# Hybrid RWKV-7 trunk on one core: the blockwise triangular inverses with level 0 inside the level loop and one transposed block in four kept in its own partition half

### What does this kernel compute?

```python
def wkv7_scan(r, w, k, v, kk, a, s0):
    def step(S, inp):
        r_t, w_t, k_t, v_t, kk_t, a_t = inp
        s_kk = jnp.einsum('zbhvk,zbhk->zbhv', S, kk_t)
        S = (S * w_t[..., None, :] - s_kk[..., None] * (kk_t * a_t)[..., None, :]
             + v_t[..., :, None] * k_t[..., None, :])
        return S, jnp.einsum('zbhvk,zbhk->zbhv', S, r_t)
...
    s_fin, ys = lax.scan(step, s0, xs)
```

### Which lines change?

All of it lies in the even mixer's `heads`. Of the four transposed inverse blocks of a tile, that of (z, hh) = (0, 0) is now produced, kept and used in the partition half of its own block instead of the opposite half (`near_middle`, `near_turned`). The middle product that belongs to it is written into unused columns of the PSUM bank of another tile's correction, and VectorE copies it to `yw`; the other three are copied by ScalarE as before, 192 columns wide instead of 256. A correction of tile g and a middle product of tile m are issued interleaved as one round (`round_of`). Level 0 runs as the other levels, with a middle product of its own, so that the loop has 5 passes instead of 4 and `first_correct` is gone. VectorE's masked write of direction 1 is split in two. One chunk of `keys` moves from before level 0 into the loop; the leftovers of the previous pair are spread differently; ScalarE moves one block per tile at the corners; the final copies to `mat` are 6 instead of 10.

Lines that are left out are only removed ones, which stand in the kernel above.

```diff
--- before.py
+++ after.py
@@ -811,6 +811,9 @@
             slotN = lambda z, hh: (1 - z) * 2 * HD + hh * HD
             zbank = lambda g: (4, 6)[g % 2]
             mbank = lambda g: 2 + g % 2
+            far_bank = lambda g: (2, 3, 2, 3, 1)[g]
+            far_at = lambda g: P if g == NT - 1 else 0
+            near_at = 5 * HD
             CORNERS = ((0, 2, 0), (2, NT, 1))
             NZ = LEVELS * NT
             s0f = s0.rearrange("p z t n -> p (z t) n")
@@ -818,7 +821,7 @@
             halves = ((0, NS), (NS, T))
             Q, K, VV = 0, 1, 2
             QUERY_ENDS = (0, 3, NT)
-            TAIL = ((0, 1), (2, 3), (4, 5), (6,), (7,), ())
+            TAIL = ((0,), (1, 2), (3, 4), (5,), (6, 7), ())
             def cells_of(ap, j):
@@ -1005,44 +1008,59 @@
                             pe.wait_ge(sem(name), n).then_inc(sem(name), -n)
-                        def diagonal(ap, lo, hi):
-                            return ap[lo:hi, :, :, 0, lo:hi].rearrange("p z h n -> p (z h) n")
-                        def first_correct(g):
-                            zb = zbank(g)
+                        def far_middle(g, z, hh):
+                            at = far_at(g) + (z * 2 + hh) * HD
                             for k, (lo, hi) in enumerate(HALF):
                                 to, te = HALF[1 - k]
-                                pe.matmul(ps[to:te, zb, 0:4 * HD].rearrange("p (u n) -> p u n", u=4), eye64[lo:hi], diagonal(mat[:, g], lo, hi), start=True, stop=True)
...
+                                last = pe.matmul(ps[to:te, far_bank(g), at:at + HD], mat[lo:hi, g, z, hh, 0, lo:hi], inv(g, z, hh, lo, hi), start=True, stop=True)
+                            return last
+                        def near_middle(g, bank, at):
+                            for lo, hi in HALF:
+                                last = pe.matmul(ps[lo:hi, bank, at:at + HD], mat[lo:hi, g, 0, 0, 0, lo:hi], inv(g, 0, 0, lo, hi), start=True, stop=True)
+                            return last
+                        def straight(g, z, hh):
+                            for lo, hi in HALF:
+                                pe.matmul(ps[lo:hi, zbank(g), slotT(z, hh):slotT(z, hh) + HD], yw[lo:hi, g, z, hh], invT(g, z, hh, lo, hi), start=True, stop=True)
+                        def far_turned(g, z, hh, both):
+                            for k, (lo, hi) in enumerate(HALF):
+                                if both or k != z:
+                                    to, te = HALF[1 - k]
+                                    pe.matmul(ps[to:te, zbank(g) + 1, slotN(z, hh):slotN(z, hh) + HD], invT(g, z, hh, lo, hi), yw[lo:hi, g, z, hh], start=True, stop=True)
+                        def near_turned(g, both):
+                            for lo, hi in HALF if both else HALF[0:1]:
+                                last = pe.matmul(ps[lo:hi, zbank(g), 4 * HD:5 * HD], invT(g, 0, 0, lo, hi), yw[lo:hi, g, 0, 0], start=True, stop=True)
+                            return last
+                        def round_of(g, m, far_free, both=True):
+                            for z, hh in ((0, 1), (1, 0), (1, 1)):
+                                straight(g, z, hh)
+                                far_turned(g, z, hh, both)
+                            straight(g, 0, 0)
+                            if far_free:
+                                take("yw_copied", far_free)
+                            far_middle(m, 0, 1)
+                            near_middle(m, zbank(g), near_at)
+                            far_middle(m, 1, 0)
+                            near_turned(g, both).then_inc(sem("z_ready"), 1)
+                            far_middle(m, 1, 1).then_inc(sem("yw_ready"), 1)
+                        def last_correct(g):
+                            for z, hh in ((0, 1), (1, 0), (1, 1), (0, 0)):
+                                straight(g, z, hh)
+                                if z or hh:
+                                    far_turned(g, z, hh, False)
+                            near_turned(g, False).then_inc(sem("z_ready"), 1)
                         def corner_middle(g):
@@ -1058,87 +1076,77 @@
                             for hh in range(2):
                                 for z, (lo, hi) in enumerate(HALF):
                                     at = (g - first) * P + hh * HD
-                                    last = pe.matmul(ps[lo:hi, bank, at:at + HD], yw[lo:hi, g, 0, hh], invT(g, z, hh, lo, hi), start=True, stop=True)
+                                    block = yw[lo:hi, g, 1, 0] if z == 0 and hh == 0 else invT(g, z, hh, lo, hi)
+                                    last = pe.matmul(ps[lo:hi, bank, at:at + HD], yw[lo:hi, g, 0, hh], block, start=True, stop=True)
                             if g == end - 1:
                                 last.then_inc(sem("corner_ready"), 1)
                         def keys(tt):
-                            at = slice(tt * P, tt * P + P) if isinstance(tt, int) else bass.ds(tt * P, P)
+                            at = bass.ds(tt * P, P)
                             for c in range(KC):
                                 last = pe.matmul(pair(0)[:, at], win[:, c, K], h[:, c, at], start=c == 0, stop=c == KC - 1)
                             last.then_inc(sem("keys_ready"), 1)
-                        first_correct(0)
-                        first_correct(1)
+                        pe.wait_ge(sem("invT_reset"), 1).then_inc(sem("invT_reset"), -1)
                         pe.wait_ge(sem("yvar_read"), 1).then_inc(sem("yvar_read"), -1)
-                        pe.wait_ge(sem("r_copied"), 1).then_inc(sem("r_copied"), -1)
...
+                        for g in range(3):
+                            last = near_middle(g, zbank(0), near_at + g * HD)
+                        last.then_inc(sem("near_ready"), 1)
+                        for g in range(3):
+                            if g == 2:
+                                pe.wait_ge(sem("r_copied"), 1).then_inc(sem("r_copied"), -1)
+                                if following:
+                                    take_weights()
+                                take("yw_copied", 1)
+                            far_middle(g, 0, 1)
+                            far_middle(g, 1, 0)
+                            far_middle(g, 1, 1).then_inc(sem("yw_ready"), 1)
+                        with pe.Fori(0, LEVELS - 1) as lev:
+                            take("x_new", 8)
+                            round_of(0, 3, 1)
+                            round_of(1, 4, 0)
                             take("x_new", 4)
-                            correct(0)
                             take("yw_copied", 1)
-                            middle(3)
-                            correct(1)
+                            round_of(2, 0, 0)
+                            take("x_new", 4)
                             take("yw_copied", 1)
-                            middle(4)
...
+                            round_of(3, 1, 0)
+                            take("x_new", 4)
                             take("yw_copied", 1)
-                            middle(2)
+                            round_of(4, 2, 1)
                             if following:
                                 keys(lev)
+                        take("x_new", 8)
+                        round_of(0, 3, 1, False)
+                        round_of(1, 4, 0, False)
                         take("x_new", 4)
-                        correct(0, False)
                         take("yw_copied", 1)
-                        middle(3)
-                        correct(1, False)
+                        last_correct(2)
+                        corner_middle(0)
+                        take("x_new", 4)
                         take("yw_copied", 1)
-                        middle(4)
-                        take("x_new", 2)
-                        correct(2, False)
+                        last_correct(3)
+                        corner_middle(1)
+                        take("x_new", 4)
+                        take("yw_copied", 1)
+                        last_correct(4)
                         take("yw_copied", 2)
-                        corner_middle(0)
-                        take("x_new", 2)
-                        correct(3, False)
-                        corner_middle(1)
-                        take("x_new", 2)
-                        correct(4, False)
-                        take("yw_copied", 1)
                         corner_middle(2)
-                        take("x_new", 2)
-                        take("yw_copied", 1)
+                        take("x_new", 4)
+                        take("yw_copied", 2)
                         corner_middle(3)
                         if following:
                             slot_read()
                         corner(0)
                         corner(1)
-                        take("x_new", 2)
-                        take("yw_copied", 1)
+                        take("x_new", 4)
```

(74 more changed lines are left out.)

7 lines of the change are left out of this document (removed).

### What did one profiled run look like?

How to read it: one execution, slowest core, us unless ns; L and a number is a source line. 1 busy time by engine, 2 the same in 40 slices (tenths; PEclk the granted TensorE clock), 3 DMA queues, 4 the chain that set the end, 5 groups by cost and what they waited for, 6 DMA issues and landing times. The chain is left out here.

```text
span 2399.4 us, 56100 instructions
## 1 busy us (share of the span) xinstructions
PE 2243.7 (94%) x23412; PEld 1282.6 (53%) x23412; DVE 936.9 (39%) x1965; ACT 397.0 (17%) x685; POOL 167.3 (7%) x162
## 2 busy tenths in 40 slices
PE   5998989999888889999999999889998999999997
PEld 2446777777676765544444444545555444444444
DVE  2357666676757621211111111479613111111113
ACT  2022323232323201000000000211312000000001
POOL 1001010100101000000000000000000000000000
PEclk8998999999999999999999999899999999999999
DMA  9981010101000035799999999502036999999995
GB/s 369 386 316 32 2 33 2 32 2 32 13 22 21 2 122 197 268 383 393 395 396 393 394 396 390 193 1 70 1 140 255 395 397 394 393 397 393 392 392 172
DMA packets 181670, 538.56 MB, mean 224 GB/s; under 512 B 12545, under 2 KB 54145, under 8 KB 181410
## 3 DMA queue, kind: packets, MB, share of 16 engines
q1 hardware_dynamic: 175202, 515.16, 55.8%
q0 software_dynamic: 6336, 21.63, 3.8%
HBM read 510.81 MB, written 25.95 MB: 224 GB/s over the span
## 5 line engine op out<-in xcount | busy, mean ns | idle before, releaser
L2108 PE MATMUL ps<-raw,xs 128*64 128x512 f32 x3072 | 673.8, 596 | 4.0 <-PEq L2102 3.9
L2108 PEld LDWEIGHTS ps<-raw,xs 128*64 128x64 f32 x3072 | 217.7, 137 | 431.0 <-issue 429.6
L2120 PE MATMUL ps<-raw,xs 128*32 128x256 f32 x6144 | 342.3, 380 | 3.2 <-PEq L2102 3.2
L2120 PEld LDWEIGHTS ps<-raw,xs 128*32 128x32 f32 x6144 | 195.1, 110 | 134.0 <-issue 10.4
L2299 DVE SCALAR_TENSOR_TENSOR h<-h,ps 128x768 f32<-128x768 f32 x32 | 30.5, 954 | 461.9 <-DVEq L2298 461.9
L1644 DVE COPY_PREDICATED wk<-m,ps 128x128 f32<-128x128 uint8 x360 | 101.4, 352 | 116.4 <-DVEq L1640 116.2
L2426 PE MATMUL ps<-h,raw 128*128 128x512 f32 (+1 forms) x448 | 124.7, 440 | 7.2 <-PEq L2417 7.2
L2227 ACT ACTIVATE h<-ps 128x768 f32<-128x768 f32 x32 | 25.9, 811 | 595.1 <-ACTq L2226 595.1
L900 PE MATMUL ps<-h,wk 128*128 128x512 f32 (+1 forms) x416 | 121.4, 438 | 1.5 <-PEq L1216 1.3
L1030 PE MATMUL ps<-wk 64*64 64x64 f32 x2400 | 102.9, 223 | 14.5 <-PEq L1006 13.8
L1044 PE MATMUL ps<-wk 64*64 64x64 f32 x2400 | 98.5, 219 | 5.0 <-PEq L1006 3.2
(11 more groups left out here) (333 smaller groups left out, 2643.9 us busy)
## 6 DMA issues: line engine op xcount, KB each, us to landing
raw<-in_moe_w_gate SPq DMA_DIRECT2D x64, 2048.0 KB, 18.0
raw<-in_moe_w_up SPq DMA_DIRECT2D x64, 2048.0 KB, 20.0
raw<-in_moe_w_down SPq DMA_DIRECT2D x64, 2048.0 KB, 19.1
wk<-in_mod_w SPq DMA_DIRECT2D x24, 2048.0 KB, 12.1
wk<-in_ev_w_in SPq DMA_DIRECT2D x18, 512.0 KB, 5.3
raw<-in_od_w_in SPq DMA_DIRECT2D x4, 2048.0 KB, 15.2
hrow<-rows SPq DMA_DIRECT2D x10, 512.0 KB, 2.9
ysum<-low SPq DMA_DIRECT2D x10, 512.0 KB
```

What stands on the lines that cost most here:

```text
L2108: last = pe.matmul(ps[to:to + CAPS, bank_of(kind, ee)], XS[ee][:, c, 0:CAPS], raw[:, slot(l, 2 * m + c // 4), c % 4, 8 * to:8 * to + 512], ...
L2120: last = pe.matmul(ps[to:to + 32, bank_of(kind, ee) + 1, 0:256], XS[ee][:, c, CAPS:], raw[:, slot(l, 2 * m + c // 4), c % 4, 8 * to:8 * to ...
```

### How fast was the old version?

| what | value |
|---|---|
| median of 3 runs | 2405.17 us (2402.86 to 2405.58) |
| the profiled execution | 2401.35 us, span 2399.4 us |
| mean granted clock of TensorE | 0.983 |
| TensorE matmul busy over the span | 2243.7 us (94%) |
| VectorE busy | 936.9 us (39%) |
| ScalarE busy | 397.0 us (17%) |
| straight and transposed corrections, L1030 and L1034 | 102.9 and 97.0 us of TensorE, 2400 and 2160 records |
| middle products, L1044 | 98.5 us of TensorE, 2400 records |
| masked writes, L1644 | 101.4 us of VectorE, 360 instructions |
| copies of middle products, L1336 | 65.8 us of ScalarE, 180 instructions |

### What was predicted before the run?

TensorE was taken to set the pace, with VectorE becoming level or limiting after the change. Net 4 us for each of five pairs, 20 us, less 3 us given back, made 17 us less: 2388 us, range 2378 to 2402.

### Did it help?

New time over old: 1.0082, so slower.

| kernel | median us | against the kernel before, 95% interval |
|---|---|---|
| before | 2405.38 | |
| changed | 2424.86 (2423.2 to 2426.7) | 1.0082 (1.0064 to 1.0099) |

What follows compares the result with a forecast made beforehand.

Steps and rivals of the forecast that it cites:

- TensorE's round became shorter: In a steady round, 24 matmuls dealt evenly over the quadrants take about 0.72 us instead of 0.93, giving back 0.2 us.
- The price that the forecast put on the middle product: In TensorE's steady round before the change, the middle product has 0.40 us, 50 ns a matmul.
- VectorE's cost: Four VectorE instructions for two: 0.70 to 0.78 us a round at later levels, 0.9 to 1.0 at the first two.
- VectorE becomes level with TensorE or limits: In the level loop's rounds, VectorE's 0.70 to 0.78 us at later levels meets or exceeds TensorE's about 0.72 us.
- 4.6 us less for levels 1 to 4: Level 1 to the start of level 5, in each of five pairs: 25.1 us instead of 29.7.
- the strongest way to the other side: Small VectorE instructions near 0.25 us each, rounds 1.05 us, levels half a microsecond longer, 2412 us; chance of slower 0.06.
- The step on level 0: Level 0 waits for its copied middle products but loses one key chunk ahead of it: no change.
- The last pair: The last pair has no key chunks, so its VectorE work shows: 3 us given back.
- level 5: At level 5, VectorE's longer writes with a drain each lose perhaps 0.5 us.

### Why was the prediction wrong?

**The main cause.** The change was to win time in the level loop, and it won almost none there, while taking level 0 into the loop put a middle product, its copy and a full round (a tile's correction with the middle product of another) in front of each pair's first masked write. The start, from the first mask of the matrices to that write, takes 133.0 us instead of 119.9 us over the six pairs, 13.1 us of the 20.5 us that the inverse stage lost. Tried alone on the kernel before, level 0 in the loop took 2419.6 us, 15.7 us more than the kernel before, where the whole change costs 19.5 us.

**Right: TensorE's round became shorter.** The forecast was that 24 matmuls dealt evenly over the four quadrants take 0.72 us instead of 0.93 us. In the trace two rounds without a wait between them start 0.75 us apart. The price that the forecast put on the middle product, 50 ns a matmul, was low: in the kernel before its matmuls follow each other every 58 ns. The 16 matmuls of a round that used the two off-diagonal quadrants, 8 of them of the middle product, make up the 0.93 us at that rate.

**Right: VectorE's cost.** Four instructions were put at 0.70 to 0.78 us a round at the later levels, and take 0.69 us. At the first two levels they were put at 0.9 to 1.0 us, and take 0.78 us.

**The step that failed: "VectorE becomes level with TensorE or limits".** The prediction took the time of a round as the larger of the two engines' times. But a bank pair is written by TensorE, read by VectorE and only then free, and the middle product needs what VectorE has just written as well. With two bank pairs the time of a round is at least half of the whole way round. That is 0.69 us on VectorE, 0.33 us until TensorE starts, 1.06 us until VectorE can start again, in sum 2.08 us and 1.04 us a round. The change shortened TensorE's round but not this way. Before, the same way took 0.49, at most 0.23 and 1.02 us, which is 0.87 us a round, just below TensorE's 0.93 us: there was little to win from a faster TensorE even with VectorE as it was. VectorE's part then grew by 0.20 us, and the rest of the way from at most 1.25 to 1.39 us. Four steps of a level take 4.10 to 4.18 us, where those shown of the kernel before took 4.12 us. The forecast was 4.6 us less for levels 1 to 4 of each of five pairs, 23 us; they measured 1.4 us less in all. A part of the 4.6 us was in the pair that the forecast read: its level 1 had taken 8.0 us, where three of the five had taken 6.8 to 6.9 us, so that levels 1 to 4 were 29.7 us there and 29.1 us in the mean.

The forecast named rounds of 1.05 us as the strongest way to the other side, from small VectorE instructions at 0.25 us each, and 2412 us with them. That the rounds came out close to this figure, at 1.04 us, is luck: VectorE's four instructions take 0.69 us together, and the waits on the way round make the rest.

Two kernels show this ring of two bank pairs and not only its sum. With 0.24 us taken from VectorE's part the round fell to 0.92 us and the kernel to 2410.4 us. With the same copy cut in four instructions the round rose to 1.12 us and the kernel to 2444.7 us. Both expectations, 2408 and 2442 us, came from the ring alone; the second was partly lucky, since VectorE's part grew by 0.19 us instead of the 0.24 us assumed, and the ring with 0.19 us accounts for some 14 of the 20 us. In these two and in the changed kernel TensorE starts 0.30 to 0.34 us after the end of VectorE's part. ScalarE's copies, which the trace names as what released TensorE in some rounds, were the same in all three. They ended at nearly the same moment, and were not what the rounds waited for.

The Trainium skill, page "TensorEngine Tiling (Array Packing)", section "Performance Considerations", warns of this side of packing: a TensorE sped up by tiles can leave the copying out of PSUM as the limit. The traces agree in direction, but VectorE still idles 0.67 to 0.81 us in every second round of the level shown, so here it is the order of the two and not VectorE's throughput. The 0.33 us between VectorE's recorded end and TensorE's start fit the Trainium skill, page "Perfetto Trace Analysis", section "DVE / Act Engine Instruction": the profiled end of an instruction comes before its semaphore update has reached the other engines.

**The step on level 0.** The prediction said that level 0's wait for copied middle products would be paid by the key chunk that leaves its front: no change. The key chunk had stood behind the first two corrections, so it delayed the third tile, and VectorE's first write never waited for it. The start grew by 13.1 us in all and level 0 fell by 2.9 us, 10.2 us more together.

**The last pair.** It was given back 3 us. It lost 10.0 us in its inverse stage, 57.7 to 67.8 us, and 1.9 us behind it. It has no key chunks on TensorE to hide the ring or VectorE's leftovers, and levels 1 to 4 grew from 24.6 to 30.5 us. With level 0 alone moved into the loop the same stage took 60.6 us, so most of this belongs to the near block (the one kept in its own half), its two more VectorE instructions and the new places of the leftovers, which were not tried apart. The 1.9 us behind it were lost with level 0 alone as well (1.8 us). With TensorE busy for only 4.2 of 7.4 us in level 4, its granted clock then fell to 0.53 in level 5. Where the leftovers stood at the level ends and dummy matmuls filled TensorE there, the clock stayed at 1.00 and level 5 took 7.2 us instead of 8.8 us; that kernel took 2422.8 us, so this is a small part of the loss. The clock was not in the prediction at all. That the idle time of TensorE brought its fall is likely and not shown: in another kernel, with 4.2 of 6.5 us busy in level 4, it stayed at 1.00.

**Mis-sized: level 5.** The longer writes with a drain each were put at 0.5 us a pair. Level 5 cost 0.7 us more in the pairs with a following one, of which 0.4 us went away when two of VectorE's four instructions were left out, and 5.7 us in all with the last pair, whose clock fell.

**What stays open.** The near block without the new level 0 was not tried. Its share, about 4 us by the medians and 6.8 us by the traces, is the difference of the changed kernel and the one with level 0 alone, whose intervals overlap. That it is so small fits what it gives and takes: in the pairs with key chunks it shortens the stretch at a level's end, and it lengthens level 1 (47.2 us against 43.0 us with level 0 alone, over the six pairs) and level 5 (44.8 against 39.1 us). Whether the ring is closed by the bank pair or by the data, since the middle product reads what VectorE has just written, was not separated: one wait stands for both, so more banks alone may win nothing. Why level 0 takes from 7.1 to 10.5 us in different pairs was not settled; the traces show TensorE waiting for "issue" there, and the instruction queue's transfers near it. In the kernel before it was level 1 that varied, from 6.8 to 9.0 us in the pairs with key chunks, with such a wait of 1.65 us in the longest, while level 0 took 8.2 to 8.4 us. Level 1 is the first pass of the loop there as level 0 is in the changed kernel, so the variation seems to go with the first pass.

### What carries over to other kernels?

Where two engines hand a few buffers back and forth, add up one buffer's whole way, waits between the engines included, and divide by the number of buffers; a faster engine gains only down to that figure, which here was 0.87 us against 0.93 us before anything was changed. Idle time of an engine that stands on such a way is not slack: 0.19 us more on VectorE in each round showed as 0.38 us in the four steps of a level, though VectorE had idled in every second round. And look at what stands before the first result of a pipeline that is filled anew for every group of heads: a step that is cheap in the steady state was paid there in full, six times.

### What did the runs show of the hardware?

- 64x64 float32 matmuls dealt evenly over all four quadrants run at about 31 ns each (24 in 0.75 us in the changed kernel); the middle products, on two quadrants, follow each other every 58 ns in the kernel before.
- From the end of VectorE's part in the records to TensorE's start, where TensorE waits for it, 0.30 to 0.34 us pass in the changed kernel and in those with a shorter and a longer part. It is no constant of the pair: in the kernel before, whose part ends with a masked write, 0.15 us pass in the first pair's level 1 (229.33 to 229.47).
- A 64-column copy from PSUM lasts 0.22 us in the records but holds VectorE for only about 0.14 us; three more instructions for the same 64 columns made a round's writes 0.19 us longer in start-to-end time.
- The mean granted clock fell to 0.53 behind a level in which TensorE was busy for 4.20 of 7.42 us. It stayed at 1.00 behind one with 6.21 of 7.02 us, and, in another kernel, behind one with 4.21 of 6.52 us.
